# Transposes of the next tile of x: both 128-token blocks at the end of one slot, or one block at the end of each of two

**Profiler page.** One profiled execution on the slowest core, in us unless ns is written; L12 is line 12 of the kernel. 1 busy time (PEld: TensorE's weight loads), 2 busy tenths in 40 slices (PEclk: granted clock), 3 DMA queues, 4 the chain that ended last, 5 costly groups with the idle time before them and its releaser, 6 DMA issues. The chain is left out here.

```text
span 1387.8 us, 38008 instructions; the slowest of 8 cores (1372.3 to 1387.8 us)
## 1 busy us (share of the span) xinstructions
PE 1275.0 (92%) x15683; PEld 1136.5 (82%) x15683; DVE 937.1 (68%) x1608; ACT 810.2 (58%) x1515; POOL 452.1 (33%) x339
## 2 busy tenths in 40 slices
PE   2999898999979999978889999999999989999996
PEld 1898787888867788867789999989998777998885
DVE  5546776777799724347657777777776656777776
ACT  3457777777865421345557777777775434444443
POOL 3001111111244222720534454454543330433332
PEclk8999999999999999999999999999999999999998
DMA  6724652565565754265262222222411118466640
GB/s 153 129 49 117 130 111 87 121 141 104 153 182 169 195 158 142 92 209 170 72 199 95 69 90 89 70 94 66 138 53 52 48 53 230 137 182 181 179 142 31
DMA packets 152696, 169.34 MB, mean 122 GB/s; under 512 B 8958, under 2 KB 135374, under 8 KB 152526
## 3 DMA queue, kind: packets, MB, share of 16 engines
q1 hardware_dynamic: 152526, 166.92, 43.6%
HBM read 114.85 MB, written 52.04 MB: 120 GB/s over the span
## 5 line engine op out<-in xcount | busy, mean ns | idle before, releaser
L1677 DVE CAST_PREDICATED xb<-masks_memory,bank_inv 128x512 f16<-128x512 uint32 x176 | 121.3, 708 | 57.6 <-PE bank_inv L1719 56.4
L607 POOL TENSOR_TENSOR arena<-arena 128x256 f32<-128x256 f32 x64 | 51.7, 808 | 316.1 <-ACT arena L737 311.4
L2417 POOL TENSOR_TENSOR w_split<-w_raw,w_split 128x1024 fp32r<-128x1024 f32 x22 | 77.6, 3526 | 153.9 <-ACT w_split L2551 153.9
L1135 PE MATMUL pK<-mix_even,weights 128*128 128x256 f32 x768 | 112.0, 297 | 11.9 <-DVE weights L989 10.8
L1645 ACT ACTIVATE mix_raw<-bank_inv 128x512 f16<-128x512 f32 x150 | 86.4, 598 | 50.0 <-PE bank_inv L1705 49.2
L1135 PEld LDWEIGHTS pK<-mix_even,weights 128*128 128x128 f32 x768 | 102.2, 196 | 14.4 <-DVE weights L989 11.2
L1135 PE MATMUL pK<-mix_odd,weights 128*128 128x256 f32 x768 | 111.7, 297 | 0.0
L1135 PEld LDWEIGHTS pK<-mix_odd,weights 128*128 128x128 f32 x768 | 101.8, 195 | 2.0
L737 ACT ACTIVATE arena<-masks_memory,mids 128x129 f32<-128x129 f32 x256 | 82.2, 399 | 14.3 <-DMA scratch_rows<-arena 14.3
L2000 ACT ACTIVATE res<-bank_sol 128x512 bf16<-128x512 f32 x96 | 57.4, 598 | 32.8 <-PE bank_sol L2186 19.4
L1910 POOL TENSOR_TENSOR z<-zc,ones_head 128x512 f32<-128x512 f32 x30 | 31.8, 1060 | 125.8 <-DVE zc L2056 125.8
(11 more groups left out here) (378 smaller groups left out, 3692.3 us busy)
## 6 DMA issues: line engine op xcount, KB each, us to landing
scratch_rows<-arena SPq DMA_DIRECT2D x64, 386.0 KB, 4.6
w_raw<-in_ffn_w_in_dram SPq DMA_DIRECT2D x44, 512.0 KB, 5.6
first_rows<-scratch_rows SPq DMA_DIRECT2D x16, 772.0 KB, 5.3
rows_second<-scratch_rows SPq DMA_DIRECT2D x16, 772.0 KB, 4.9
w_raw<-in_ffn_w_out_dram SPq DMA_DIRECT2D x22, 512.0 KB, 6.6
xb<-in_x_dram SPq DMA_DIRECT2D x8, 1024.0 KB, 14.9
y_normed<-y_both SPq DMA_DIRECT2D x8, 1024.0 KB, 14.6
y_both<-y_normed SPq DMA_DIRECT2D x7, 1028.0 KB, 9.2
```

Source lines behind the costliest of these rows:

```text
L607: G.tensor_tensor(sa, kk[p % 2][:, :].rearrange("q (c t) -> q c t", t=C), sa, ALU.mult).then_inc(sa_ready, 1)
L1135: mm = T_.matmul(pK[p % 2][:, 0:T], wk[:, x, p, q, :], mix[tt % 2][:, y, q, :], start=(q == 0 and j == 0), stop=(q == KC - 1 and j == 2))
L1677: V.copy_predicated(self.halves_of_heads(table, m, part), self.halves(mask.bitcast(u32), m, part).unsqueeze(1).to_broadcast([P, self.GH, s ...
L2417: nc.gpsimd.tensor_tensor(split(f % 2, LO, OUT), raw[slot(f)][:, OUT, :], split(f % 2, HI, OUT).bitcast(f32), ALU.subtract).then_inc(w_lo_ ...
```

**Starting point.**

- time, median of 2 runs: 1400.83 us (1393.57 and 1408.08)
- profiled execution, time: 1389.65 us
- profiled execution, span of the slowest core (core 5): 1387.8 us
- spans of the 8 cores: 1372.3 to 1387.8 us
- granted TensorE clock, mean of core 5: 0.979
- TensorE matmuls, busy share of the span: 92%
- VectorE, ScalarE, GpSimd: 68%, 58%, 33%
- window 198 to 240 us: TensorE, VectorE, ScalarE busy: 38.08, 30.52, 33.20 us of 42

**Computes.**

```python
def rms_norm(x, g, eps=NORM_EPS):
    x32 = x.astype(jnp.float32)
    y = x32 * lax.rsqrt(jnp.mean(x32 * x32, axis=-1, keepdims=True) + eps)
    return (y * g.astype(jnp.float32)).astype(x.dtype)

# rwkv7_time_mix, with x the normed input
xx = shift_right(x, 1) - x
xr, xw, xk, xv, xa, xg = (x + xx * mu[c] for c in range(6))
k = xk @ w_rkv[1]
w = -jax.nn.softplus(-(w0 + jnp.tanh(xw @ w1) @ w2)) - 0.5
a = jax.nn.sigmoid(a0 + (xa @ a1) @ a2)
...
kk = kk / jnp.maximum(jnp.linalg.norm(kk, axis=-1, keepdims=True), 1e-12)
k = k * (1 + (a - 1) * k_a)
```

**Modification.** Except in tile 0, block 0 of the next tile is transposed at the end of slot 2 and block 1 at the end of slot 3, on TensorE (`transposes`) and on VectorE (`take_y`) alike. The copy of the one column carried from tile to tile is now a function of its own, `carry_y`, called in the first of those slots. ScalarE scales x in slot 2 between `take_hidden` and `take_k`, in every tile.

```diff
--- before.py
+++ after.py
@@ -425,6 +425,7 @@
                 m = n - KC - LAG
                 block = n - KC * NT
                 do(n, of(n), of(m + 1), of(m), of(m - 1), divmod(block, BLOCKS) if 0 <= block < BLOCKS * NT else None)
+        turned_at = lambda tt: {3: range(TB)} if tt == 0 else {2 + b: [b] for b in range(TB)}
         own_before = lambda n: 32 * max(0, n // 2 - KC * OWN_TILE // 2)
 
         with nc.Block() as block:
@@ -825,6 +826,8 @@
                             root_x(1)
                         if p == 2:
                             take_hidden(tt)
+                            if tt + 1 < NT:
+                                scale_x(tt + 1)
                         if n < 4:
                             high_panel(4 + n)
                         if n == 4:
@@ -832,8 +835,6 @@
                         take_k(tt, p)
                         if p == 0 and tt > 0:
                             roots(tt - 1)
-                        if tt + 1 < NT and p == 2:
-                            scale_x(tt + 1)
                         if KC - 3 <= p < KC - 1:
                             high(tt + 1, p - KC + 3)
                     elif n == KC * NT:
@@ -862,7 +863,7 @@
                     dve.wait_ge(x_root, CREDIT + tt + 1)
                     V.reciprocal(rstd[:, :], rstd[:, :]).then_inc(rstd_ready, 1)
 
-                def take_y(tt):
+                def carry_y(tt):
                     s = tt % 2
 
                     dve.wait_ge(hid_made, CREDIT + tt - 1)
@@ -872,7 +873,10 @@
                         dve.wait_ge(wk_lo, 4)
                         dve.wait_ge(wk_lo_late, KC - 4)
                     V.tensor_copy(yT[s][:, :, 0:1], yT[1 - s][:, :, T:T + 1] if tt > 0 else zero[:, :, :]).then_inc(carried, 1)
-                    for b in range(TB):
+
+                def take_y(tt, blocks=range(TB)):
+                    s = tt % 2
+                    for b in blocks:
                         for q in range(2):
                             dve.wait_ge(xt_ready, CREDIT + 2 * TB * tt + 2 * b + q + 1)
                             V.tensor_tensor(yT[s][:, 4 * q:4 * q + 4, 1 + b * P:1 + (b + 1) * P],
@@ -999,6 +1003,7 @@
                 dve.wait_ge(set_up, 3)
                 mean_x(0)
                 invert_root(0)
+                carry_y(0)
                 take_y(0)
                 shift_first(0)
                 blend(0, 0)
@@ -1084,8 +1089,10 @@
                             invert_norms(tt - 1)
                             if tt + 1 < NT:
                                 invert_root(tt + 1)
-                        if p == 3 and tt + 1 < NT:
-                            take_y(tt + 1)
+                        if p == min(turned_at(tt)) and tt + 1 < NT:
+                            carry_y(tt + 1)
+                        if p in turned_at(tt) and tt + 1 < NT:
+                            take_y(tt + 1, turned_at(tt)[p])
                         if p == 4:
                             shift(tt + 1)
                             blend(tt + 1, 0)
@@ -1111,8 +1118,8 @@
             def _(pe):
                 T_ = nc.tensor
 
-                def transposes(tt):
-                    for b in range(TB):
+                def transposes(tt, blocks=range(TB)):
+                    for b in blocks:
                         pe.wait_ge(xn_ready, CREDIT + TB * tt + b + 1)
                         for q in range(2):
 
@@ -1211,8 +1218,8 @@
                         keys(tt, p, 1)
                         if p < 2:
                             hidden(tt, p)
-                        if p == 3 and tt + 1 < NT:
-                            transposes(tt + 1)
+                        if p in turned_at(tt) and tt + 1 < NT:
+                            transposes(tt + 1, turned_at(tt)[p])
                     elif n == KC * NT:
                         sums(NT - 1, KC - 1)
                     if values_of:
```

**After the run.** The edit saved 1.1% of the run time.

The changed kernel takes 1392.42 us (median of 43 runs); the kernel before, measured again beside it, takes 1405.74 us (median of 42). The ratio is 0.9886, with a 95% interval of 0.9856 to 0.9916: 1.1% faster, 12 to 20 us. In the profiled execution of the changed kernel cores 0 to 5 had a lower granted clock (0.954 to 0.963) than cores 6 and 7 (0.983), so its rows are read on core 7, whose span is 1365.3 us; core 7 of the kernel before had 1372.3 us.

A forecast was written before the change was run, and what follows sets the result against it. TensorE was taken to set the pace of the tiles of keys. Six tiles at 1.9 us made 11 us, 9 to 11 kept; from a base of 1397 us the forecast was 1387 us, range 1376 to 1400.

The forecast's parts named there:

- The main cause: In steady key tiles, TensorE's 1.94 us wait before block 1's transposes, for VectorE to empty the banks, should go.
- six waits of 1.9 us: Five waits seen before block 1's transposes and one tile before them: 11 us, of which 9 to 11 kept.
- The base: Time assumed for the kernel before: 1397 us, from two runs 14 us apart and a profiled one at 1389.65.
- the reason given for the wait: Between slots 2 and 3, a whole slot of keys lets VectorE empty the banks, removing 1.94 us a tile.
- The early copies: Slot 2: ScalarE's key copies come 0.6 us later, unneeded so soon; VectorE waits, copies block 0 in 1.27 us.
- The way to a slower kernel: VectorE's scans, 2.3 us later from slot 2, reach the L1179 wait in six tiles: +14 us, 1415 us.
- the term that the prediction put at 0 to 2 us: The wait at L1179 on ScalarE, 11.0 us in six, may take back some of the 11 us saved.

The follow-up runs named there:

- second comparison: The changed kernel run again without edit, against the kernel before in the same job: 1413.39 us against 1421.73 us, ratio 1.0015.

**Why the prediction was right, and where a step of it was not.**

The prediction said 1387 us with a range of 1376 to 1400, within 2% of before; measured were 1392.42 us and 1.1% less than before.

**The main cause is as forecast: a wait of TensorE is gone.** In five of the eight tiles TensorE stood 1.9 us between the transposes of block 0 and those of block 1 because VectorE had not emptied the two banks. In the changed kernel this wait went from 12.1 us to 0.4 us over the first 400 us of core 7, and slots 2 and 3 of a tile take 10.11 us where they took 12.35.

**The size came out low, and the sum behind it was partly luck.** The prediction summed six waits of 1.9 us, five that it had seen and one before them, to 11 us and kept 9 to 11. Measured were 16 us (12 to 20). On core 7 the waits fell by 11.7 us, but not as six of 1.9: the one before the five was 0.44 us already, and the missing part came from tile 0, whose two blocks stay together and which the prediction left out; there the wait fell from 2.04 to 0.44 us by the earlier scaling alone. Two terms were not in the sum. The transposes of block 1 took 1.23 us, split by a second short wait, and take 1.03 us now, about 1 us in all. And 6.1 us were given back at the lora matmuls, where the prediction allowed 0 to 2. What is left is about what core 7 shows: its values start 7.0 us earlier and its span is 7.0 us shorter, so nothing behind the values changed there. Why the time fell by 16 us where this core fell by 7 is open. The base was low too: 1397 us was assumed from two runs, and 42 runs gave 1405.74, so that 1387 and the measured 1392.42 us lie close partly because a base 9 us too low and a gain a few us too small cancel.

**The step that failed is the reason given for the wait.** The prediction took the whole slot between the blocks for what removes it, and the earlier scaling only for what the split needs. With the scaling alone moved, both blocks still together, the wait fell from 1.94 to 0.44 us in a tile and the two slots from 12.35 to 10.88 us; over the six tiles after tile 0 it fell from 10.1 to between 2.6 and 4.5 us. VectorE was late at the banks because its slot had been held 3.16 us for ScalarE, and ScalarE was late because it scaled x for 2.19 us after the keys' copies, having stood idle 1.61 us before them. The row of ScalarE that VectorE's L964 needs, in the kernel before on core 5, ends at 188.48 us, and L964 starts at 188.57:

```profile
187.89 0.59 ACT L727 ACTIVATE arena<-arena,one_less_half_ka,half_ka 128x256 f32<-128x256 f32 x1
```

The prediction had the 3.16, 2.19 and 1.61 us and did not join them. The split alone, with the scaling left late, brought nothing: TensorE then stood 1.88 us for the scaled block in each of six tiles, and the kernel took 1.0112 of the time before (1.0029 to 1.0194), while two identical programs differed by 1.0104 (1.0008 to 1.0199) in another comparison. The two together are needed to remove the whole wait. From one tile's transposes to the next, averaged over three tiles of one undisturbed core each, it was 45.3 us in the kernel before, 44.5 with the scaling alone, 46.5 with the split alone and 43.5 with both. The time of the kernel did not resolve the scaling alone (ratio 1.0000, 0.9947 to 1.0053).

**The early copies cost nothing that the two slots show, as forecast.** ScalarE's keys' copies start later against the keys and nobody waits for them: TensorE's row after them has no idle time in the two slots looked at. VectorE's stand for the transposes (1.05 and 0.93 us) is not followed by a wait of TensorE in those two slots. With the copies moved back to slot 3 TensorE waited 0.3 to 0.6 us a tile. The way to a slower kernel that the prediction feared, VectorE's later scans reaching the lora matmuls for 14 us in all, did not come: the wait there did rise, but behind it ScalarE's wait for the stores of rows rose from 4.8 to 13.5 us.

**What was given back** is the term that the prediction put at 0 to 2 us, the wait at the lora matmuls. On core 7 it rose from 2.8 to 8.9 us. In a second comparison the fastest core of the changed kernel was 12 us faster (1359.2 against 1371.0 us), the median core 4 us (not resolved), and the slowest not at all (1411.4 against 1405.7), with a ratio of 1.0015 (0.9965 to 1.0065). In profiled executions on two chips some neighbouring cores are disturbed: there ScalarE waits up to 8.28 us at a time for a store of rows to land, and the stretch from the first key matmul to the first values takes about the same (391.5 us on the slowest core of the kernel before, 393.3 us on that of the changed one), whatever was saved on TensorE. On such cores the wait in front of the transposes was 10.1 us in the kernel before, 2.6 with the scaling alone and nothing in the changed kernel, the wait at the lora matmuls 20.2 to 21.8, 26.0 to 29.7 and 34.4 to 36.3 us, and the values started at 418.3 to 419.6, 414.5 to 421.1 and 421.2 to 423.9 us. The Trainium skill, page "HBM Reference", section "Specifications (TRN2)", says that the two cores of a domain share its bandwidth; that the latest cores came as 0 and 1, 2 and 3, 4 and 5, or 6 and 7 agrees with it, but no run here shows that bandwidth is what they lack.

Open: what slows the stores of those pairs. Cutting the loads of x from tile 2 on to a sixteenth left waits of up to 22.3 us at the lora matmuls, so it is not those loads; the stores of the normed x, 1 MB a tile on the same queue, were not tried. That the saving is given back on such a pair rests on cores picked for being late, in single executions on two chips, and the split alone does not fit it (values at 430.3 and 437.8 us). It is argued and not shown. Why the first comparison showed 16 us and the second none in the slowest core is open as well.

**What to carry to other kernels.**

When an engine waits for a bank to be emptied, look first at what made the emptying engine late; an independent piece of work on a third engine, moved into that engine's idle time ahead, can remove most of the wait (here 10.1 us fell to between 2.6 and 4.5). Moving work earlier on one engine pays only when its inputs move with it, so each half of such a change is to be tried alone. When a program's time is that of the slowest of eight cores, compare the other cores as well: here the fastest core showed 12 us where the ratio of the slowest showed nothing.

**What the runs showed of the hardware.**

Behind some waits of TensorE of 1.9 us the granted clock was lower than before them. With the split alone, the granted clock was 1.00 up to the end of a wait of 1.88 us, then 0.75 over 2.1 us and 0.60 over the next 3, and twelve matmuls that took 1.60 us took 2.52. After a wait of 1.93 us in the kernel before, on core 4 of another execution, the first lora matmuls took 0.58, 0.42 and 0.41 us, where they took 0.38, 0.28 and 0.28 a slot earlier:

```profile
136.36 1.54 PE L1122 MATMUL pX<-ident,xb 128*128 128x128 f32 x8 [1.93 <-DVE y_both L878]
137.83 0.58 PE L1179 MATMUL pZw<-hidden,wa 64*128 64x256 f32 x1
```

The granted clock there was 1.00 up to 136.3 us and 0.50 from 138 to 140. This does not follow every such wait: behind the 1.94 us of the first profile on core 5 (start of slot 4 at 192.08) the lora matmul took 0.38 us, and on its core 7 it followed three of the five waits. The Trainium skill, page "TensorE: Matmul & The Clock Gate", section "What's actually happening", names two levels, 1.2 and 2.4 GHz. The rows agree, 0.50 being the lower one and 0.60 and 0.75 means over stretches that hold both.
